# Expert weights converted in quarters, each behind a step of the engines' work, instead of in whole matrices issued at once

**Profile.** One profiled execution on the slowest core, in us unless ns is written; L12 is line 12 of the kernel. 1 busy time (PEld: TensorE's weight loads), 2 busy tenths in 40 slices (PEclk: granted clock), 3 DMA queues, 4 the chain that ended last, 5 costly groups with the idle time before them and its releaser, 6 DMA issues. The chain is left out here.

```text
span 1892.1 us, 31577 instructions; the slowest of 8 cores (1813.2 to 1892.1 us)
## 1 busy us (share of the span) xinstructions
PE 1331.7 (70%) x11087; PEld 714.9 (38%) x11166; DVE 732.9 (39%) x1709; ACT 796.0 (42%) x1038; POOL 213.9 (11%) x252
## 2 busy tenths in 40 slices
PE   1566766667779892799666878799639957999910
PEld 0233332444445561344333444466413323333300
DVE  2344443525436651311534475444402211222258
ACT  1122121656668790122776999944202211222222
POOL 0122222200000001000100000014400000000052
PEclk9988888787889896899876999999769978999965
DMA  9765651999993007910899100044389999999577
GB/s 189 157 177 144 146 155 47 133 113 110 110 111 45 2 2 84 109 33 1 101 113 122 36 2 2 9 145 156 129 208 259 187 167 292 269 283 285 179 256 322
DMA packets 163519, 255.09 MB, mean 135 GB/s; under 512 B 78496, under 2 KB 124320, under 8 KB 160800
## 3 DMA queue, kind: packets, MB, share of 16 engines
q0 software_dynamic: 27008, 117.47, 35.4%
q1 hardware_dynamic: 127136, 129.22, 27.8%
q10 hardware_dynamic: 9216, 6.30, 1.2%
HBM read 234.09 MB, written 121.63 MB: 188 GB/s over the span
## 5 line engine op out<-in xcount | busy, mean ns | idle before, releaser
L194 PE MATMUL pair<-s_QT,s_KT 64*128 64x256 bf16 x2304 | 250.6, 296 | 89.8 <-ACT s_PTf L176 38.8
L176 ACT ACTIVATE s_PT<-pair 128x1024 bf16<-128x1024 f32 x288 | 272.3, 1065 | 98.1 <-PE pair L194 97.0
L176 ACT ACTIVATE s_PTf<-pair 128x1024 bf16<-128x1024 f32 x288 | 270.5, 1087 | 45.5 <-PE pair L194 42.1
L587 PE MATMUL bank<-s_V,s_PT 128*128 128x129 bf16 x2304 | 202.0, 237 | 66.8 <-DVE s_PT L185 34.1
L587 PEld LDWEIGHTS bank<-s_V,s_PT 128*128 128x128 bf16 x2304 | 147.4, 105 | 129.5 <-issue 129.4
L144 PE MATMUL pair<-s_xgT,s_wgb 128*128 128x512 bf16 x500 | 124.6, 391 | 51.2 <-DMA s_wub<-wu_scratch 50.6
L826 PE MATMUL bank<-s_Vp,s_PTf 128*128 128x65 bf16 x2304 | 132.0, 203 | 29.4 <-issue 21.4
L144 PE MATMUL bank<-s_wdb,s_aT 128*128 128x512 bf16 x504 | 122.2, 383 | 41.7 <-DVE s_ysb L1293 20.9
L144 PE MATMUL bank<-s_Otok,s_hT 128*128 128x512 bf16 x506 | 126.9, 395 | 21.2 <-DMA s_wF<-w_in 18.3
L826 PEld LDWEIGHTS bank<-s_Vp,s_PTf 128*128 128x128 bf16 x2304 | 95.4, 103 | 111.2 <-issue 111.1
L1190 DVE TENSOR_TENSOR s_aT<-s_sg,pair 128x512 bf16<-128x512 f32 x64 | 44.0, 688 | 240.5 <-PE pair L144 240.5
(11 more groups left out here) (165 smaller groups left out, 1548.2 us busy)
## 6 DMA issues: line engine op xcount, KB each, us to landing
ys_scratch<-s_ysb POOLq DMA_DIRECT2D x64, 512.0 KB, 8.9
s_Otok<-xb SPq DMA_DIRECT2D x32, 512.0 KB, 5.4
xs_scratch<-zeros SPq DMA_DIRECT2D x64, 256.0 KB, 5.9
wg_scratch<-wg POOLq DMA_DIRECT2D x16, 1024.0 KB, 92.1
wu_scratch<-wu POOLq DMA_DIRECT2D x16, 1024.0 KB, 93.6
wd_scratch<-wd POOLq DMA_DIRECT2D x16, 1024.0 KB, 102.4
s_wgb<-wg_scratch SPq DMA_DIRECT2D x16, 1024.0 KB, 12.0
s_wub<-wu_scratch SPq DMA_DIRECT2D x16, 1024.0 KB, 17.6
```

The source lines that it names most:

```text
L176: e.activation(out=PT[:, g % RING, :], in_=pairs[g % 2][:, :], func=AF.Exp, scale=0.125).then_inc(s["powered"], 1)
L194: mm = e.matmul(out=banks[2 * (g % 2) + z][:, k * 256:(k + 1) * 256], lhsT=KT[64 * z:64 * z + 64, st["d"], kb * 128:(kb + 1) * 128], rhs=Q ...
L587: mm = e.matmul(out=banks[4 + 2 * (u % 2) + z][:, q * 129:(q + 1) * 129], lhsT=PT[:, g % RING, at0:at0 + 128], rhs=V[:, st["kb"] + k, st[" ...
```

**Old kernel.**

- median of 3 runs: 1890.33 us (1883.32 to 1903.58)
- the profiled execution: 1893.62 us, its span 1892.1 us on core 0
- other cores of that execution: 1813.2 to 1856.3 us
- PE, DVE, ACT, POOL busy on core 0: 70%, 39%, 42%, 11% of the span
- DMA moved on core 0: 255.09 MB; device memory read 234.09 MB, written 121.63 MB
- q0, the queue of POOL's transfers: 117.47 MB, 35.4% of the 16 DMA engines' time

**Reference program.**

```python
h = rmsnorm(x); proj = h @ w_in
q_d, k_d, v_d, q_f, k_f, v_f, f_logit = split(proj)
o_d = rmsnorm(diff_attention(rope(q_d), rope(k_d), v_d, lam))   # 4 heads, two softmaxes each
o_f = forgetting_attention(q_f, k_f, v_f, cumsum(log_sigmoid(f_logit)))   # 8 heads
x = x + concat(o_d, o_f) @ w_out
hm = rmsnorm(x)
# router: best of 4 groups, best 2 of its 4 experts
for e in range(16):
    y += combine[:, e] * ((silu(hm @ w_gate[e]) * (hm @ w_up[e])) @ w_down[e])
return rmsnorm(x + y)
```

**Patch.** A conversion now moves a quarter of a matrix: of the 4096 float32 that each of 128 rows holds, 1024 columns. There are 192 of them, and each waits for a step of the work: one after each of the 24 jobs of the sweep (24 quarters, 6 matrices), one for every 4 Exp evaluations of differential attention (72 quarters, 18 matrices), one for each of the 32 key tiles of the projection (8 matrices), and one for every 4 Exp evaluations of forgetting attention up to the 253rd (64 quarters, 16 matrices). The order of experts and matrices is as before, and the count that SP waits for goes from 48 to 192.

```diff
-        def turn_weights(e, lo, hi):
-
-            for k in range(lo, hi):
-                ex = k // 3
-                dst, w = ((wgb_d, wg_d), (wub_d, wu_d), (wdb_d, wd_d))[k % 3]
-                e.dma_start(out=dst[ex].rearrange("(p a) n -> p (a n)", p=128),
-                            in_=w[ex].rearrange("(p a) n -> p (a n)", p=128)).then_inc(turned16[ex], 16)
+        def turn_weights(e, k):
+
+            ex, which, part = k // 12, k // 4 % 3, k % 4
+            dst, w = ((wgb_d, wg_d), (wub_d, wu_d), (wdb_d, wd_d))[which]
+            cols = slice(1024 * part, 1024 * part + 1024)
+            e.dma_start(out=dst[ex].rearrange("(p a) n -> p (a n)", p=128)[:, cols],
+                        in_=w[ex].rearrange("(p a) n -> p (a n)", p=128)[:, cols]).then_inc(turned16[ex], 16)
...
                                 e.tensor_tensor(out=rot[k % 2][1][:], in0=tBc, in1=tAs, op=ALU.add).then_inc(roped, 1)
+                                turn_weights(e, k)
...
-                            turn_weights(e, 0, 24)
+
+                            for k in range(72):
+                                e.wait_ge(s["powered"], 4 * k + 1)
+                                turn_weights(e, 24 + k)
...
-                            turn_weights(e, 24, 34)
+
+                            for k in range(32):
+                                e.wait_ge(k_done, k + 1)
+                                turn_weights(e, 96 + k)
...
-                        turn_weights(e, 34, 48)
+
+                        for k in range(64):
+                            e.wait_ge(s["powered"], 4 * k + 1)
+                            turn_weights(e, 128 + k)
...
-                    e.wait_ge(turned16[ex], 48)
+                    e.wait_ge(turned16[ex], 16 * 12)
```

**Effect.** The edit saved 7.2% of the run time.

| | median us | runs | against before, interval of 95% |
|---|---|---|---|
| after | 1774.6 | 1751.4 to 1865.3 | 0.928 (0.916 to 0.940) |
| after, timed a second time | 1768.6 | 1745.7 to 1783.8 | 0.936 (0.925 to 0.947) |

Two of the first four executions of after, of 1784.3 and 1865.3 us, count as slow (in the latter the cores of one die had a granted clock of 0.77 to 0.78, the others 0.89 to 0.90), and slow ones are left out of the ratios.

A forecast was written before the change was run, and what follows sets the result against it. Core 0 was taken as bound by PE's instruction fetches behind long conversion packets in the attentions and a late `onesf` in the projection. -51 + 3 - 41 + 3 - 33 + 10 = -109 us gave 1782 us, range 1735 to 1840.

The forecast's parts named there:

- Differential attention: Stage term: with paced quarters it runs at its quiet rate throughout, 319.2 us against 370.4, -51, plus 3.
- the 3 us for badly met fetches: Allowance added in each attention for instruction fetches that meet a quarter badly, ends 0 and 15 us.
- Forgetting attention: Stage term: with paced quarters it runs at its quiet rate, 275.2 us against 316.0, -41, plus 3.
- Projection: At its start `onesf` no longer stands behind ten matrices, landing in 7.4 us instead of 40.3: -33.
- The sweep: 24 quarters beside its own transfers make relocations land later; POOL's issue is covered: +10 us, ends 0 and +40.
- A quarter: Time one quarter takes on the DMA engines: 2.4 us taken, with 1.2 and 5.4 as ends.
- the rival of slow quarters: Quarters over 3.8 us pile up through both attentions; at 5.4 us +149, 2040 us; chance 0.05.
- The loss goes with the bytes: Rival: a matrix costs the attentions the same whole or in four; only the projection gains, -25, 1865 us; chance 0.07.
- The gap of PE is not the fetch: Rival: PE's stops are not late instruction fetches; only projection and sweep change, -23, 1867 us; chance 0.06.
- the one on core 7: Core 7's quick attention steps beside full DMA engines: a fetch stands behind two 2.4 us packets without loss, not two of 4.75.
- its other half, at most one quarter ahead of a fetch at this pace: In differential attention engines are free almost half the time; at most one quarter, 2.4 us of packets, stands before a fetch.
- whatever holds core 0 35.8 us behind core 3: Unexplained lag of the slowest core before; its absence would give 1745 us, used for the range's low end.

The follow-up runs named there:

- constants first: Before, with POOL's ten projection matrices waiting until the three constants have landed; ratio to before 0.990, projection 164.0 us.
- the kernel with a single row: After, with the sweep's quarters moved to differential attention and POOL issuing one 2 KB row behind each sweep job; first Exp at 331.5 us.
- Quarters, no waits: After without the waits in the three blocks behind the sweep, quarters issued all at once; ratio to before 0.975, attentions 339.7 and 299.7 us.
- two quarters in flight: After, but behind the sweep each quarter waits only for the one two before it to land; ratio to before 0.962, attentions 313.9 and 277.0 us.
- Four in flight: After, but behind the sweep each quarter waits only for the one four before it to land; attentions 329.7 and 288.9 us, one profiled execution.

**Why the prediction was right, and the step that was not.**

The forecast was 1782 us in a range of 1735 to 1840; it became 1774.6 and 1768.6. The four stages that the change touches gained 121 us on core 0 and 107 in the medians, where the sum had 109.

- **Differential attention**, -51 + 3: -56.6. Its last 72 steps are at the 79.9 us that the prediction took for all four repeats, the first repeat is shorter, about 74 us, and the 3 us for badly met fetches did not come: no stop at all.
- **Forgetting attention**, -41 + 3: -38.5. **Projection**, -33: -34.7, and "constants first" shows it alone.
- **The sweep**, +10: +8.4 on core 0, +14 in the median. The cause was named rightly, relocations that land later behind quarters, and POOL's issue was indeed covered (the kernel with a single row).
- **A quarter** takes 2.2 us and not 2.4, inside the pace of 4.4 and 3.8, so the rival of slow quarters fell. (Its own sum was some 11 us too high: 389 us of quarters at 1.49 us a step are 261 of the 288 steps, and differential attention would be 419 us and not 430.) From issue to landing a quarter took 4.9 to 5.3 us in the median, near the 5.4 of the prediction's bad end and more than the pace, so at times two were under way; but the engines are busy with it for 2.2 us only, and nothing piled up. The DMA rows are at two to seven tenths, a little below the five to seven that were announced.
- **The loss goes with the bytes**: fell. After moves 18 and 16 matrices through the attentions, where before moved 24 and 14, and loses nothing.
- **The gap of PE is not the fetch**: fell, as far as its numbers go; the attentions gained their 95 us, and the stops of before end behind a fetch in 146 cases of 149. That by the Trainium skill, page "Runtime: NRT & Kernel Launch", section "Instruction fetch mechanics", the cost of crossing a block of instructions is mostly hidden, holds in after: on core 0 the DMA view counts 12 fetches for PE in steps 24 to 144, and no stop. It does not hold in before, where 12 fetches came with nine stops of 40.8 us.

The step that failed is the one on core 7: that full engines do no harm as long as packets are short, "a fetch may thus stand behind two packets of 2.4 us without loss", and that a quarter is short in this sense. "Quarters, no waits" has packets of some 0.3 us, full engines, and still half of the loss in differential attention and two thirds in forgetting attention. The observation on core 7 was right, and other cores repeat it (2 stops in 21 fetches). But its packets were short by a doubled rate, while its neighbour converted nothing, and cutting a matrix into quarters does not bring that rate: with both cores converting it stays at 112 GB/s. The forecast stood because its other half, at most one quarter ahead of a fetch at this pace, was the one that carried the gain. With the pace taken away the same reasoning would have promised 322 us where 339.7 were measured.

That the slowest core gained 128.8 us in the profiled executions (1892.1 to 1763.3), and not the sum of the four stages of core 0, rests on the experts' stage: before's slowest core had 35 us of extra time there, after's has 16 (381.9 against a median of 366.0). The latter are not such a bad passage: core 7's granted clock is 0.81 there (1570 to 1640 us), where core 0's is 1.00. The range had taken core 0's part in only as "whatever holds core 0 35.8 us behind core 3", so that the total came within 1% of the forecast is partly luck.

**What to carry to other kernels.**

When background transfers run beside matrix work, look at the stops of PE for which no engine is named, and at whether an instruction fetch lies in each. What removed them here is that little stands in front of a fetch: a pace tied to the work's own semaphores, or two quarters in flight, does that, and at this pace whole matrices do nearly as well. Four in flight already cost 16 and 13 us. Look at the rate in GB/s beside the busy share, too: full engines at twice the rate did hardly any harm. Smaller transfers matter where the foreground has transfers of its own that must land soon. And a block that ends with a barrier can end late by what its issuing engine has still queued (18 us in POOL's DRAIN here), so stop issuing early enough before it.

**What the runs showed of the hardware that I had not expected.**

The experts' stage has bad passages on some core in many of the profiled executions, with the change and without. In the chain of waits of before's core 0, window 1420 to 1800, two of the longest pieces are these (start, us, what):

```profile
1487.04 26.08 SPq L1245
1530.83 21.24 SPq L1245
```

They are SP's issues of the transposing load of an expert's rows (`s_xgT` from `xs_scratch`), of which the 16 have a median of 5.5 us on that core and none is over 12 on core 3. From one expert's first matrix product to the next's, three experts then took 44.5, 34.0 and 25.8 us instead of 23.0. From 1485 to 1515 the packets of 256 bytes of this load took 0.10 us in the mean, from 1400 to 1480 0.03. What sets it off was not settled; it moves from core to core, and as the time is that of the slowest core, it makes much of the scatter between runs of every kernel here.

Second, 24 x 128 writes of 8 bytes, 1.6% of the DMA engines' time, cost the sweep 26 us more than none (one profiled execution), where 6 MB of quarters cost it 16. Third, two neighbouring cores share some 220 GB/s of conversions, and one of them alone moves about as much (before, cores 6 and 7: 114 and 108 from 985 to 1005, then 215 on core 6 alone).
